# Last scores ahead of the second value slab, attention reordered to it, and x loaded first from ScalarE's queue

### Which function is being tuned?

```python
h = rmsnorm(x, norm_mix_pre[i])
proj = h @ w_in[i]                       # q, k, v, forget logits, pool and SSM columns
attn = forgetting_attention(q, k, v, log_f)   # softmax(q k^T/8 + c_q - c_k, causal) @ v, 8 heads of 64
pool = pooling_mixer(...)                # causal window means, a 64x64 product for each group
ssm  = ssm_mixer(...)                    # diagonal complex scan, y = gelu(y); y * sigmoid(y @ w_glu + b_glu)
mixed = concatenate([rmsnorm(attn), rmsnorm(pool), rmsnorm(ssm)])
x = x + rmsnorm(mixed @ w_out[i], norm_mix_post[i])
x = x + rmsnorm(ffn(rmsnorm(x)))         # dense SwiGLU, or top-2-of-8 experts
```

### Which lines change?

x is loaded by ScalarE's queue, first of all, and no longer by SyncE's behind the parameters and constants. ScalarE squares the first block of x before its second small table step; VectorE starts the scan's steps before it waits for the constants, and normalizes x earlier among the phase rows. TensorE's opening fill has five matmuls of 256 columns in place of seven. In both layers the scores of pieces 4 and 5 stand ahead of the second value slab. The transposed heads use four banks (0, 1, 7, 4) in place of two. The GLU product stands behind the first two turned heads. ScalarE makes all exponentials and the GELU's tanh ahead of the cast of slab 0 and of the copies of V, and casts slab 2 later; VectorE makes the low parts of slabs 0, 1 and 2 later.

```diff
@@ -270,7 +270,7 @@
         SCORE_BANK = (0, 1, 2, 3, 0, 1)
         BU_BANK = (4, 5, 2, 3, 4, 5, 4, 5)
-        PT_BANK = (7, 4)
+        PT_BANK = (0, 1, 7, 4)
         MIX_BANKS = (0, 1, 4, 7)
         OUT_TILES = (4, 6, 0, 2)
@@ -431,8 +431,6 @@
             sp.dma_start(PAR[:, :, 0:NVEC], params[:, :, 0:NVEC]).then_inc(vec_in, 16)
             sp.dma_start(CST[:, 0:C_MASK], consts[:, 0:C_MASK]).then_inc(id_in, 16)
-            for n in range(TB):
-                sp.dma_start(X[:, n, :], x[n * P:(n + 1) * P, :]).then_inc(x_in[n], 16)
             for l in range(LAYERS):
                 b = BASE_MIX[l]
                 for n in range(8):
@@ -605,7 +603,7 @@
                             if c:
                                 t.then_inc(bu_done, 1)
-                for _ in range(11 if l else 7):
+                for _ in range(11 if l else 5):
                     zero_bank(0, T)
                 norm_transpose(2 * l)
@@ -736,9 +734,9 @@
                 for n in range(4):
                     scores(n)
                 scan_out(3)
-                value_slab(1)
                 for n in (4, 5):
                     scores(n)
+                value_slab(1)
                 def glu():
@@ -768,11 +766,13 @@
                 def turn_head(h):
                     pe.wait_ge(pn_done, 6 * l + 3 + h // 2)
-                    if h >= 2:
-                        pe.wait_ge(pt_done, 8 * l + h - 1)
                     if h == 0:
+                        pe.wait_ge(ex_done, 6 * l + 6)
+                    if h == 2:
                         pe.wait_ge(qkv_done, 6 * l + 6)
-                    dst = bank[PT_BANK[h % 2]]
+                    if h >= 4:
+                        pe.wait_ge(pt_done, 8 * l + h - 3)
+                    dst = bank[PT_BANK[h % 4]]
                     nc.tensor.transpose(dst[:, 0:P], P0[:, h, :], ident)
                     nc.tensor.transpose(dst[:, P:2 * P], P1[:, h, 0:P], ident)
                     nc.tensor.transpose(dst[:, 2 * P:3 * P], P1[:, h, P:T], ident).then_inc(pt_ps, 1)
@@ -795,17 +795,19 @@
                             t.then_inc(slabs_used, 1)
                     return t
-                for h in range(4):
-                    turn_head(h)
+                turn_head(0)
+                turn_head(1)
+                glu()
+                turn_head(2)
+                turn_head(3)
                 pair_out(0)
-                glu()
                 turn_head(4)
                 turn_head(5)
                 pair_out(1)
                 turn_head(6)
                 turn_head(7)
+                pair_out(2)
                 branch_sum(1, (SQ[:, 6, :], SQ[:, 7, :]), bank[6][:, T:2 * T])
-                pair_out(2)
                 pair_out(3)
                 project(0, (0,))
                 branch_sum(2, [SQ[:, k, :] for k in range(4)], bank[5][:, 0:T])
@@ -1166,7 +1168,6 @@
             def mixer(l):
                 base = BASE_MIX[l]
                 if l == 0:
-                    square_x(0, 0)
                     square_x(0, 1)
                 tiles(2 * l)
                 if l == 0:
@@ -1233,7 +1234,7 @@
                 def copy_head(h):
                     act.wait_ge(pt_ps, 8 * l + h + 1)
-                    nc.scalar.copy(PTS[:, h % 4, :], bank[PT_BANK[h % 2]][:, 0:3 * P]).then_inc(pt_done, 1)
+                    nc.scalar.copy(PTS[:, h % 4, :], bank[PT_BANK[h % 4]][:, 0:3 * P]).then_inc(pt_done, 1)
                 def squares_out(m):
@@ -1246,8 +1247,6 @@
                 act.wait_ge(slabs_used, base + 6)
                 heads_out(ka[:, 1, :, :, :], bank[3], 1.0).then_inc(qkv_done, 1)
                 high_out(1)
-                act.wait_ge(y_done, 8 * l + 6)
-                high_out(0)
                 def numerators(n):
@@ -1264,27 +1263,26 @@
                 for n in range(4):
                     numerators(n)
-                high_out(2)
                 act.wait_ge(ys_done, l + 1)
                 nc.scalar.activation(SG[:, :, :], YS[:, :, :], ACT.Square).then_inc(y2_done, 1)
+                numerators(4)
+                numerators(5)
+                act.wait_ge(gu_done, l + 1)
+                nc.scalar.activation(SG[:, :, :], SG[:, :, :], ACT.Tanh, scale=GELU_SCALE * GELU_CUBE).then_inc(th_done, 1)
+                act.wait_ge(y_done, 8 * l + 6)
+                high_out(0)
                 for n, bk in enumerate((7, 4)):
                     act.wait_ge(slabs_used, base + 8)
                     nc.scalar.copy(V[:, n, :], bank[bk][:, :]).then_inc(qkv_done, 1)
                 copy_head(0)
                 copy_head(1)
-                numerators(4)
-                act.wait_ge(gu_done, l + 1)
-                nc.scalar.activation(SG[:, :, :], SG[:, :, :], ACT.Tanh, scale=GELU_SCALE * GELU_CUBE).then_inc(th_done, 1)
-                numerators(5)
-                copy_head(2)
-                copy_head(3)
                 act.wait_ge(glu_ps, l + 1)
                 act.wait_ge(hb_done, l + 1)
                 for m in range(2):
                     t = nc.scalar.activation(SG[:, m, :], bank[5][:, m * T:(m + 1) * T], ACT.Tanh, scale=0.25, bias=HB[:, m:m + 1])
                 t.then_inc(sg_done, 1)
-                copy_head(4)
-                copy_head(5)
+                for h in range(2, 6):
+                    copy_head(h)
                 act.wait_ge(mt_ssm, l + 1)
                 nc.scalar.activation(SQ[:, 6:8, :], MT[:, 6:8, :], ACT.Square).then_inc(bsq, 1)
                 copy_head(6)
@@ -1294,8 +1292,9 @@
                 branch_root(1, bank[6][:, T:2 * T], SJ * SCH)
                 squares_out(1).then_inc(bsq, 1)
                 high_mix(1)
+                high_out(2)
+                branch_root(2, bank[5][:, 0:T], HEADS * DH)
                 high_out(3)
-                branch_root(2, bank[5][:, 0:T], HEADS * DH)
                 high_mix(2)
                 high_mix(3)
                 if l:
@@ -1416,8 +1415,11 @@
                         if h:
                             root(True, 3, b)
+            for n in range(TB):
+                act.dma_start(X[:, n, :], x[n * P:(n + 1) * P, :]).then_inc(x_in[n], 16)
             act.wait_ge(vec_in, 16)
             scan_tables(0, 0)
+            square_x(0, 0)
             scan_tables(0, 1)
             mixer(0)
             dense()
@@ -1599,12 +1601,12 @@
                 link(TS(s(11), s(10), ROUND, None, ALU.add))
                 link(TS(s(11), s(11), -ROUND, None, ALU.add))
                 link(TT(s(10), s(10), s(11), ALU.subtract))
+                if meanwhile:
+                    meanwhile(0)
                 for j in range(SJ):
                     t = TS(COS[:, j, :], iota, s(10)[:, j:j + 1], ROUND, ALU.mult, ALU.add)
                     if meanwhile and j in (2, 5):
-                        meanwhile(j // 3)
-                if meanwhile:
-                    meanwhile(2)
+                        meanwhile(j // 3 + 1)
                 link(t)
                 link(TT(s(15), a_re, a_re, ALU.mult))
                 link(TT(s(16), a_im, a_im, ALU.mult))
@@ -1795,22 +1797,21 @@
                 for a in range(2):
                     t = STT(YS[:, a, :], UT[:, a, :], d[:, a:a + 1], bank[6][:, a * T:(a + 1) * T], ALU.mult, ALU.add)
                 t.then_inc(ys_done, 1)
-                rest_out(l, 0)
-                for n in range(4):
-                    softmax_scale(l, n)
                 softmax_max(l, 4)
+                softmax_max(l, 5)
                 dve.wait_ge(y2_done, l + 1)
                 STT(SG[:, :, :], SG[:, :, :], 1.0 / GELU_CUBE, YS[:, :, :], ALU.add, ALU.mult).then_inc(gu_done, 1)
-                softmax_max(l, 5)
+                for n in range(3):
+                    softmax_scale(l, n)
                 dve.wait_ge(th_done, l + 1)
                 STT(GY[:, :, :], SG[:, :, :], 1.0, YS[:, :, :], ALU.add, ALU.mult).then_inc(gy_done, 1)
-                softmax_scale(l, 4)
-                softmax_scale(l, 5)
+                for n in range(3, 6):
+                    softmax_scale(l, n)
+                rest_out(l, 0)
+                dve.wait_ge(sg_done, l + 1)
+                STT(MT[:, 6:8, :], SG[:, :, :], 1.0, GY[:, :, :], ALU.add, ALU.mult).then_inc(mt_ssm, 1)
                 branch_norm(l, 0)
                 branch_scale(l, 0, (4, 5))
-                dve.wait_ge(sg_done, l + 1)
-                STT(MT[:, 6:8, :], SG[:, :, :], 1.0, GY[:, :, :], ALU.add, ALU.mult).then_inc(mt_ssm, 1)
-                rest_out(l, 1)
                 rest_mix(l, 0)
                 def heads_in(m):
@@ -1820,13 +1821,14 @@
                         .then_inc(ot_done, 1)
                 heads_in(0)
-                rest_out(l, 2)
                 heads_in(1)
                 branch_norm(l, 1)
                 branch_scale(l, 1, (6, 7))
+                rest_out(l, 1)
                 rest_mix(l, 1)
                 branch_norm(l, 2)
                 branch_scale(l, 2, (0, 1, 2, 3))
+                rest_out(l, 2)
                 rest_mix(l, 2)
```

(2 more changed lines are left out.)

### What did one profiled run look like?

The page is one execution under the profiler, slowest core; times in us unless marked ns, Lnnn a source line. Parts: engine busy times, 40 slices in busy tenths (PEclk is TensorE's granted clock), DMA queues, the critical chain, the costliest instruction groups (busy, mean ns, idle before and its releaser), DMA issues.

```text
span 1421.1 us, 17476 instructions
## 1 busy us (share of the span) xinstructions
PE 1396.9 (98%) x6992; PEld 1162.3 (82%) x6992; DVE 1234.1 (87%) x1295; ACT 891.6 (63%) x827; POOL 31.4 (2%) x35
## 2 busy tenths in 40 slices
PE   8999999999999999999999999999999999999997
PEld 6878999997777788888888888888888888888875
DVE  7987567646887999999999999999999999999997
ACT  4265344333365777777777677776777777777765
POOL 1000000001001100000000000000000000002000
PEclk9999999999999999999999999999999999999999
DMA  9516555442107999999999999999999999999992
GB/s 380 183 36 270 220 196 189 178 163 82 68 16 299 405 397 366 390 395 365 372 394 354 383 401 376 370 387 390 366 366 412 364 374 397 385 367 389 424 357 80
DMA packets 70677, 437.14 MB, mean 308 GB/s; under 512 B 7312, under 2 KB 15536, under 8 KB 20160
## 3 DMA queue, kind: packets, MB, share of 16 engines
q1 hardware_dynamic: 67616, 425.42, 77.4%
q10 hardware_dynamic: 1824, 6.36, 1.2%
q0 software_dynamic: 1152, 4.19, 0.7%
HBM read 424.90 MB, written 11.04 MB: 307 GB/s over the span
## 4 chain that ended last, share of the span: by engine, by line
PE 66%; DVE 2%; ACT 0%; issue 0%; DVEq 0%
PE bank L962 42%; PE bank L936 21%; PE bank L995 2%; DVE WL L1983 1%; PE bank L925 0%; ACT WH L1342 0%; PE bank L912 0%; DVE HT L1965 0%; PE bank L550 0%; DVE HT L2056 0%; PE bank L1018 0%; DVE X L1552 0%; DVE XN L2059 0%; DVE HT L1963 0%; PE bank L566 0%
## 5 line engine op out<-in xcount | busy, mean ns | idle before, releaser
L1983 DVE TENSOR_TENSOR WL<-RING,WH 128x2048 fp32r<-128x2048 f32 x335 | 765.8, 2289 | 52.4 <-ACT WH L1342 42.4
L1342 ACT CAST WH<-RING 128x2048 fp32r<-128x2048 f32 x335 | 639.5, 1909 | 255.0 <-PE bank L962 192.5
L962 PE MATMUL bank<-WH,XGH 128*128 128x512 f32 x896 | 360.4, 402 | 0.7 <-DVE WL L1983 0.7
L962 PE MATMUL bank<-WH,XGL 128*128 128x512 f32 x896 | 350.8, 392 | 0.0
L962 PE MATMUL bank<-WL,XGH 128*128 128x512 f32 x896 | 349.2, 390 | 0.0
L962 PEld LDWEIGHTS bank<-WH,XGL 128*128 128x128 f32 x896 | 168.1, 188 | 37.3
L962 PEld LDWEIGHTS bank<-WH,XGH 128*128 128x128 f32 x896 | 168.2, 188 | 33.0 <-DVE WL L1983 1.5
L962 PEld LDWEIGHTS bank<-WL,XGH 128*128 128x128 f32 x896 | 168.7, 188 | 32.3
L936 PE MATMUL bank<-WH,ATH 128*128 128x512 f32 x448 | 138.6, 390 | 0.1
L936 PE MATMUL bank<-WL,ATH 128*128 128x512 f32 x448 | 138.3, 389 | 0.0
L936 PE MATMUL bank<-WH,ATL 128*128 128x512 f32 x448 | 138.3, 389 | 0.0
(11 more groups left out here) (299 smaller groups left out, 1419.6 us busy)
## 6 DMA issues: line engine op xcount, KB each, us to landing
RING<-w_moe SPq DMA_DIRECT2D x336, 1024.0 KB, 6.9
RING<-w_trunk SPq DMA_DIRECT2D x57, 1024.0 KB, 4.9
xg_scratch<-CST SPq DMA_DIRECT2D x8, 512.0 KB, 6.3
XT<-xg_scratch SPq DMA_DIRECT2D x7, 512.0 KB, 8.6
y_scratch<-YE ACTq DMA_DIRECT2D x7, 512.0 KB, 8.4
GB<-g_post ACTq DMA_DIRECT2D x4, 512.0 KB, 5.0
PAR<-params SPq DMA_DIRECT2D x1, 1920.0 KB, 13.4
CST<-consts SPq DMA_DIRECT2D x1, 1032.0 KB, 15.3
```

The source lines that it names most:

```text
L962: t = nc.tensor.matmul(bank[u % 2][0:SLOTS, :], x_[:, kt, :], w_[:, k, :], start=kt == 0 and o == 0, stop=kt == KT - 1 and o == 2)
L1342: nc.scalar.copy(WH[:, (n - 1) % NSPLIT, :], RING[:, (BASE_MOE + n - 1) % NSLOT, :]).then_inc(wh_done, 1)
L1983: TT(WL[:, (n - 1) % NSPLIT, :], RING[:, (BASE_MOE + n - 1) % NSLOT, :], WH[:, (n - 1) % NSPLIT, :].bitcast(F32), ALU.subtract).then_inc(s ...
```

### How long did it take before?

| | |
|---|---|
| time, median of 3 | 1423.42 us (1423.29 to 1423.55) |
| the profiled execution | 1422.92 us, span 1421.1 us |
| mean granted clock of TensorE | 0.998 |
| TensorE busy (matmul) | 1396.9 us, 98% |
| VectorE busy | 1234.1 us, 87% |
| ScalarE busy | 891.6 us, 63% |
| DMA | 437.14 MB, mean 308 GB/s |
| a low part of a weight slab in the mixer (VectorE) | 2.28 us |
| a high part of a weight slab in the mixer (ScalarE) | about 1.9 us |

### What was predicted before the run?

The prediction took the first 13 us and each layer's stretch from last scan output to output projection as what matters, before a TensorE-bound expert stage: 1.1 + 2 x 1.1 = 3.3 us, 1423.4 to 1420.1 us, 8 in 10 between 1417.8 and 1422.6.

### Did it help?

About level: a run takes 0.27% less time than it did.

| | before | after |
|---|---|---|
| time, median of 10 | 1423.41 us | 1419.44 us |
| ratio | | 0.9973 (95% interval 0.9965 to 0.9981) |
| the profiled execution | 1422.92 us, span 1421.1 | 1420.59 us, span 1418.7 |

The change saves 4.0 us; the interval of the ratio makes that 2.7 to 5.0. The profiled execution of after is the longest of its ten. Its last write of x begins 3.64 us sooner than before (1413.53 against 1417.17), but SyncE takes 3.47 us to issue the four stores of the output behind it, where it took 2.52.

A forecast was written before the change was run, and what follows sets the result against it.

The forecast's parts named there:

- the start: First 13 us: VectorE starts near 3.4, normalizes near 7.3; 1.1 us of nearly 2 us expected at TensorE's first projection (13.24).
- the two mixers: Attention order in both layers: 1.1 us saved per layer, 2 x 1.1 us in the sum.
- All three engines' lists: Last heads' masks, exponentials, scales and GELU run under the value slab, so TensorE's turns, with four banks, find them ready.
- The end of the slab and the first projection: Layer's attention stretch: slab ends near 87.6, about 0.4 us later; first projection near 96.5, 2.4 us sooner than 98.87.
- the wait for the exponentials that free banks 0 and 1: Attention, before the value slab: the last scores go first and wait for these exponentials; no separate size given.
- What of it stays: Projection: of 2.4 us sooner, 1.1 us per layer remains, as VectorE's postponed low parts (2.28 each) stall TensorE 0.9 us.
- the count of the work up to slab 2: TensorE done with slab 1 near 110.7, low part near 110.8, mix's low half near 111.5; slab 2 begins near 111.6.
- VectorE's last low part: End of the projection's weight slabs: VectorE's last pieces end about when they do in the kernel before.
- The way to a slower time: Both layers: postponed low parts make TensorE wait over 2 us more at slabs 1 to 3; about 1424.5 us.
- Passing on the shift: Behind the mixers: the expert stage is TensorE-bound, so what the earlier stretches save should reach the end.

### Why was the prediction right, and where it was not?

The time was forecast at 1420.1 us, within 1417.8 to 1422.6; 1419.44 was measured, a gain of 4.0 us where 3.3 were forecast. The sum came near in part by luck, because its two terms were off in opposite directions: the start was forecast to save 1.1 us and saved nothing, and the two mixers were forecast to save 2.2 us and saved 4.0.

**The main cause of the measured outcome is the new order of the attention part, taken as a whole, 2.0 us in each of the two layers.** The kernel with this whole order and the old start took 1419.13 us against 1423.24, 4.1 us faster. Before, TensorE stood idle for 2.24 us between the last scan output and the output projection: 1.2 us for the squares of the SSM branch, 0.8 us for the gated GELU input, 0.3 us for a copied head. These are the ends of chains on ScalarE and VectorE that were still unfinished when the value slab ended. After, the masks, exponentials and the GELU run under the slab's 7 us, and TensorE's idle time there is 0 of 17.90 us.

How the 2.0 us divide inside the new order was not measured. The wait of 0.8 us went because the GELU's output is made under the slab (86.19 in place of 90.17). The wait of 1.2 us had another delay in it beside the slab: the tanh of the SSM gate was ready at 93.78, but VectorE took up the gate's product only at 94.96, behind the norm of the pool branch. The change turns these two round and also puts the GLU product ahead of two turned heads. An estimate from these rows gives 1.2 us for the turn on VectorE, as much as the wait, and no run made it alone. So that the work under the slab brings all of the 2.0 us is not shown.

With two banks for the turned heads in place of four, the new kernel took 1419.48 us, so the extra banks bring nothing that shows.

**All three engines' lists.** The forecast counted on ScalarE's and VectorE's work moving under the slab, and TensorE's order does not do that by itself. With the scores put ahead of the slab on TensorE alone the kernel took 1427.92 us, 4.7 us slower. VectorE masked the fifth score piece only at 86.57 to 87.72, ScalarE stood idle for 4.04 us ahead of the copy of V, and TensorE waited 1.3 us for that copy. The opposite (ScalarE's and VectorE's lists changed, TensorE's not) was not tried.

**The end of the slab and the first projection** were forecast at 87.6 and 96.5 us, without a shift of the start. Less the 0.39 us by which this trace starts later, they came at 87.6 and 96.4. The gain of 2.4 us up to there was right. Two details were not. The forecast calls 87.6 about 0.4 us later than slab and scores end in the kernel before; by its rows they end at 87.46 (85.57 and 1.89), so it is 0.1 us. And the wait for the exponentials that free banks 0 and 1 does not show: TensorE's view of waits has no row there, and the eight score matmuls took 2.11 us in place of 1.89.

**What of it stays** was the mis-sized term: 1.1 us a layer was forecast, 2.04 and 1.97 were measured. The step that failed is the count of the work up to slab 2. TensorE was put to be done with slab 1 at 110.7, and was done at 110.54, which is 110.15 without the late start. VectorE's low part of slab 2 was put to end at 110.8, and it ended at 110.30, which is 109.9 without the late start. So TensorE's wait ahead of slab 2 was 0.51 us and not 0.9. Slab 2 began at 111.05 (110.66 without the late start), where 111.6 was forecast and 112.77 was its start before: 2.1 us sooner and not 1.2. The larger part of the difference, 0.55 of 0.94 us, is slab 1, and 0.39 is the wait. The forecast also has no word on the old wait of 0.6 us ahead of the attention's sum of squares, which is gone. The mechanism, a price for postponing the low parts, was right. VectorE's last low part, forecast to end about when it did, ended at 113.7 us against 114.3, and 1.0 us sooner without the late start. With those two low parts postponed alone, the kernel took 1424.63 us, 1.2 us slower than the kernel before (the interval just reaches no change), with waits of 0.3 and 0.5 us at slabs 1 and 2.

**The start** was forecast to bring 1.1 us, and that failed. The step put VectorE's start near 3.4 us and the first normalization near 7.3, which takes the parameters to land at 3.05 us as before, with x issued beside them. They let ScalarE go on at 4.69, and the constants released TensorE at 6.64 in place of 4.55, with 1 MB of x in flight beside them. VectorE's chain begins with the parameters, so it started at 5.01 and normalized at 8.78. With the new start alone the kernel took 1423.27 us against 1423.24: nothing. With only x moved to the front it took 1425.02 us, 1.8 us slower, with VectorE's first step at 6.97; from 2.1 us on large transfers were in flight in both kernels, so what differs is x at 0.74. So the rest of the start edits is worth as much as moving x costs.

The Trainium skill states what bears on this in "DMA: Bandwidth & Descriptors", section "Issuing engines are not separate DMA queues": transfers issued by different engines run on the same 16 DMA engines and interleave, so issuing from another engine saves only issue time. The trace agrees: the two queues issued at 0.73 and 0.74, and the 55 KB of parameters took 3.9 us to land in place of 2.3.

**The way to a slower time**, VectorE's postponed low parts taking over 2 us more from TensorE, did not come: TensorE waited 0.82 us for them in layer 0, and 0.6 us of old wait went.

**Passing on the shift.** That the stages behind the mixers pass the gain to the end was right: the shift is 3.62 us behind the second mixer and 3.64 at the output rows.

### What carries over to other kernels?

Where a long block of TensorE's work needs nothing from the other engines, put it behind the short pieces that feed them, and move their lists along with it. In those lists look for work whose input is ready and that stands behind work nobody waits for yet, as the SSM gate's product did here for 1.2 us; what taking it first alone is worth was not run. The order of one engine alone can cost more (4.7 us here) than the order of all three brings (4.1 us). When a load is moved to the front on another queue, look at what small transfer the first chain waits for: here it landed 1.6 us later beside the large one. One profile of a start is one draw: the same code put the first projection between 13.24 and 13.73 us, more than the effect that was read from a pair of traces.

### What did the runs show that was not expected?

A 55 KB transfer issued at 0.73 us landed after 2.3 us when x was issued behind it in the same queue, and after 3.9 us when 1 MB of x was issued from ScalarE's queue at the same time; 256 KB of constants went from 3.0 to 5.1 us. Being first in its own queue did not protect the small transfer. In the four traces with x issued from ScalarE's queue the 55 KB took 3.9 to 4.2 us and the constants 5.1 to 5.4.

The issue of the four output stores took 2.52 us in the traces of before and of all six experiments, and 3.47 us in that of after, whose time was 1.15 us above its median. What delays the stores there is not known.
